# Second expert product turned round: activations as the loaded operand, weight rows moving, the prompt's rows in four column groups

## Chip, core and metric

The kernel runs on one core of a Trainium2 chip, as one launch. The metric is the time on the device in microseconds (us). The kernel before was run three times: 4451.14 us in the median, 4449.66 to 4455.37.

## The reference, cut to what matters

Two layers of a trunk over 128 prompt rows and 1024 sample rows of width 1024. Each layer ends in an expert-choice mixture of 16 experts. It is run once over the prompt's rows and once over the sample's rows:

```python
aff = softmax((xf @ w_router[l]).astype(f32), axis=-1)
cap = EC_CAPACITY * t // N_EXPERTS          # 2 * 1024 // 16 = 128 sample rows, 2 * 128 // 16 = 16 prompt rows
gate, idx = lax.top_k(aff.T, cap)           # each expert takes its own rows
xe = xf[idx]
h = silu(einsum('ecd,edf->ecf', xe, w_e1[l])) * einsum('ecd,edf->ecf', xe, w_e3[l])
ye = einsum('ecf,efd->ecd', h, w_e2[l]) * gate[..., None]
out = zeros_like(xf).at[idx.reshape(-1)].add(ye.reshape(-1, d))
```

The model width D and the expert width FF are both 1024, all in float32. "Second product" is the one with `w_e2`.

## The kernel before, in words

A layer is four stages: front, scan, mixer output and experts. After the second layer a last stage adds the expert output to the residual. The change is in the experts' stage (`experts`), with one more zeroing transfer in the mixer's output and two more columns in a table of constants.

Rows for an expert: 128 sample rows and 16 prompt rows, together CAP = 144. KD = KF = 8 pieces of 128. One pass of the loop over experts e does, on the tensor engine (PE):

- for each of the 8 pieces j of FF, `up_products(j)` (L2559): 16 matmuls, for w1 and w3 and 8 pieces of D each. A 128x128 piece of the weights is loaded and the 144 turned rows `xT` move through it. The result is FF by rows, in the PSUM tile `hb`.
- ScalarE makes the silu (L2602), VectorE the product `hT` (L2711), 128 by 144.
- `down_products(j)` (L2567) follows one piece behind: 8 matmuls. For each piece c of D a 128x128 piece of w2 is loaded and the 144 columns of `hT` move. The sums of the whole expert stay in three PSUM banks, `acc`, as D by rows, that is turned.
- At the end VectorE (L2733, L2734) and ScalarE (L2606, L2607) copy `acc` into `yT` and `yTp`, and in the next expert, after its first up-products, `turn_y` (L2521, L2522) turns them back with nine PE transposes into the PSUM tiles `tr` and `trp`. There the 16 prompt rows stand as 128 pieces of 128 numbers (a row of 1024 is 8 such pieces).
- VectorE's `output` (L2683, L2684) multiplies by the gate into `ye` and `yp`, and GpSimd scatters both into the HBM buffer `moe` with two indirect DMAs that add (L2490): 128 rows of 4 KB, and 128 pieces of 512 B.
- The gathering of the next expert's rows (`turn_x`, L2514, L2515, at j = 6) and the ranking of the affinities for the expert after (VectorE throughout, `sum_picks` L2529 and L2530 and `turn_picks` L2535 and L2536 on PE at the end) run beside it.

`sum_picks` already uses column groups: eight matmuls whose loaded operand has 32 columns, with output partitions 32q to 32q+31 for q = 0 to 3.

The weights of two pieces j (w1, w3 and w2: 3 MB) are in one slot of a ring of three. SP issues the loads when `w_used` of the slot has risen, after the second `down_products` of the slot. PE waits for nothing else than the semaphores written in the code. The count of semaphores starts at 1. A float32 matmul stands in the trace as two MATMUL records, each with its own LDWEIGHTS; a transpose against the identity as one.

Of the kernel before, what the change touches and what calls it, by code (L numbers as in the profile page):

```python
# [18 lines left out]
ALU = mybir.AluOpType  # L19
# [2063 lines left out]
def mixer_output(nc, T, B, l):  # L2083
# [3 lines left out]
    with stage(nc, "mixer", l) as st:  # L2087
# [34 lines left out]
        with st.block() as block:  # L2122
            @block.sync
            def _(sp):
# [24 lines left out]
                for t in range(0, TILES):  # L2149
# [13 lines left out]
                sp.wait_ge(moe_zero, 16 * TILES + 1)  # L2163
# [224 lines left out]
def experts(nc, T, B, l):  # L2388
# [11 lines left out]
    PER_BANK = 512 // CAP  # L2400
    with stage(nc, "ffn", l) as st:
# [17 lines left out]
        picks = st.sb("picks", [P, E_N + 2, 4])  # L2419
        acc, hb = st.ps("acc", [P, 3, 512]), st.ps("hb", [P, 2, 512])  # L2420
        tr, trp = st.ps("tr", [P, D]), st.ps("trp", [P, 512])
        xpT, ypT = trp[:, 0:P], trp[:, P:2 * P]
# [4 lines left out]
        idx_done, turned, xT_done, h_prod, silu_done, h_done, yT_done = (  # L2427
            st.sem(x) for x in ("idx_done", "turned", "xT_done", "h_prod", "silu_done", "h_done", "yT_done"))
        y_turned, y_done, rows_added, passed = (st.sem(x) for x in ("y_turned", "y_done", "rows_added", "passed"))
# [4 lines left out]
        part = lambda c: acc[:, c // PER_BANK, (c % PER_BANK) * CAP:(c % PER_BANK + 1) * CAP]  # L2434
        pieces = lambda name: T[name].rearrange("r (k c) -> (r k) c", c=P)

        def by_piece(b):

            n = min(PER_BANK, KD - b * PER_BANK)
            return slice(b * PER_BANK, b * PER_BANK + n), acc[:, b, 0:n * CAP].rearrange("p (k c) -> p k c", c=CAP)  # L2440

# [13 lines left out]
        with st.block() as block:  # L2455
# [22 lines left out]
            def _(pool):  # L2478
                def gather():
                    for dst, src, k in ((xe, T["xhat"], 0), (xp, pieces("xhat"), 1)):  # L2480
                        at = bass.IndirectOffsetOnAxis(ap=g_idx[:, k:k + 1].bitcast(U32), axis=0)
                        pool.indirect_dma_start(dst[:], None, src, at).then_inc(gathered, 16)  # L2482

                def scatter(e):
# [3 lines left out]
                    for src, dst, k in ((ye, T["moe"], 0), (yp, pieces("moe"), 1)):  # L2488
# [20 lines left out]
            def _(pe):  # L2509
# [40 lines left out]
                def body(e, s, first):  # L2550
# [23 lines left out]
                    if not first:  # L2574
                        turn_y(e - 1)
# [36 lines left out]
            def _(dve):  # L2612
                own, step = dsem, Steps()
                dve.memset(counts[:], 0.0).then_inc(own, step())
                dve.memset(pair[:], 0.0).then_inc(own, step())
                dve.tensor_tensor(later[:], B.masks[:, 1, :], B.ident, ALU.subtract).then_inc(own, step())
# [35 lines left out]
                def rank_picked(e):  # L2652
# [5 lines left out]
                    dve.tensor_copy(picks[:, e, 3:4], slot_p[:, 1:2]).then_inc(own, step())  # L2658

                def index(idx, e, signal):  # L2660
# [3 lines left out]
                    dve.tensor_copy(idx[:], picks[:, e, 0:4:2]).then_inc(own, step())  # L2664
# [29 lines left out]
                index(g_idx, 0, idx_done)  # L2694
# [11 lines left out]
                def body(e, s, first):  # L2706
                    for j in range(KF):
# [3 lines left out]
                        dve.tensor_tensor(hT[:, b, :], en[:, b], hb[:, b, CAP:2 * CAP], ALU.mult).then_inc(h_done, 1)  # L2711
                        if j == 0:
# [4 lines left out]
                            index(g_idx, e + 1, idx_done)  # L2717
# [13 lines left out]
                    dve.wait_ge(w_used[slot_of(e, KF - 1)], fills(e, KF - 1) + 2)  # L2731
                    k, y = by_piece(0)
# [169 lines left out]
```

## Time and profile before

| | |
|---|---|
| three runs, median | 4451.14 us |
| profiled execution | 4446.32 us |
| its span | 4444.3 us |
| PE busy | 3881.5 us, 87% |
| PE weight loads busy | 3009.2 us, 68% |
| VectorE busy | 2144.0 us, 48% |
| ScalarE, GpSimd busy | 975.0 us, 1061.9 us |
| mean granted clock of PE | 0.929 |

The profiled execution has its own time, 2.0 us above its span; the rows below are of this execution. In the digits by slice, each slice is 111 us. The experts' stages are from about 1387 to 2200 us and from about 3570 to 4390 us. A busy PE can still be waiting inside a pipelined matmul; what counts is the distance between the starts of matmuls.

### The profile page before, as it was taken

The numbers are of one execution on the slowest core, as the hardware profiler recorded it, in microseconds if no ns is written. First come the engines' busy times: TensorE is split into PE (matmuls) and PEld (weight loads), VectorE is DVE, ScalarE is ACT, GpSimd is POOL, SyncE is SP. The second block draws the span as 40 slices with busy tenths as digits, with TensorE's granted clock in tenths as the row PEclk, the third lists the DMA queues.
The fourth block names the chain that finished last, engine by engine and source line by source line (L and its number), as shares of the span: only waits on it lengthen the run. The fifth ranks groups of instructions, "written<-read, shape, count | busy, mean of one in ns | idle before, by whom it ended". The sixth has DMA issues, their size and how long they took to land. (4 is left out here: it accounts for less than half of the span.)

```text
span 4444.3 us, 80407 instructions
## 1 busy us (share of the span) xinstructions
PE 3881.5 (87%) x33680; PEld 3009.2 (68%) x33680; DVE 2144.0 (48%) x4904; ACT 975.0 (22%) x1962; POOL 1061.9 (24%) x1092
## 2 busy tenths in 40 slices
PE   4999967888697999999769998788878699999994
PEld 3444546776456999999744445566654389999994
DVE  3335046656465454544453330556646564445544
ACT  2233134444110000000033321444331100000001
POOL 0036034453220100001040450354522100100003
PEclk9999978888898999999889998888889799999997
DMA  7557353331526888888564752334226368888884
GB/s 269 169 188 249 128 131 77 81 69 34 199 97 212 290 284 281 281 294 289 175 229 152 246 196 70 90 80 94 57 55 219 122 228 291 294 279 282 283 291 172
DMA packets 557877, 836.17 MB, mean 188 GB/s; under 512 B 85864, under 2 KB 403368, under 8 KB 551372
## 3 DMA queue, kind: packets, MB, share of 16 engines
q1 hardware_dynamic: 474476, 720.51, 49.8%
q10 hardware_dynamic: 67840, 71.59, 4.9%
q0 software_dynamic: 15200, 38.94, 3.5%
q8 instruction: 266, 4.36, 0.4%
q14 instruction: 95, 0.78, 0.1%
HBM read 698.83 MB, written 132.10 MB: 187 GB/s over the span
## 5 line engine op out<-in xcount | busy, mean ns | idle before, releaser
L2559 PE MATMUL ffn_hb<-ffn_xT,ffn_w 128*128 128x144 f32 x8192 | 1048.5, 286 | 0.0
L2559 PEld LDWEIGHTS ffn_hb<-ffn_xT,ffn_w 128*128 128x128 f32 x8192 | 1019.6, 190 | 2.3 <-issue 1.0
L521 PE MATMUL front_acc<-front_w,front_xmT 128*128 128x512 f32 (+2 forms) x2304 | 877.3, 540 | 18.2 <-DVE front_xmT L782 18.2
L521 PEld LDWEIGHTS front_acc<-front_w,front_xmT 128*128 128x128 f32 x2304 | 436.4, 192 | 445.1 <-issue 418.4
L2567 PE MATMUL ffn_acc<-ffn_hT,ffn_w 128*128 128x144 f32 x4096 | 547.2, 287 | 0.0
L2567 PEld LDWEIGHTS ffn_acc<-ffn_hT,ffn_w 128*128 128x128 f32 x4096 | 518.5, 190 | 6.7 <-issue 6.7
L2602 ACT ACTIVATE ffn_en<-ffn_hb 128x144 f32<-128x144 f32 x256 | 74.5, 291 | 1446.3 <-PE ffn_hb L2559 1446.3
L2482 POOL DMA_INDIRECT ffn_xe<-scratch_xhat,ffn_g_idx x34 | 34.2, 1007 | 1466.9 <-DVEq L2667 1424.7
L2711 DVE TENSOR_TENSOR ffn_hT<-ffn_en,ffn_hb 128x144 f32<-128x144 f32 x256 | 77.8, 304 | 582.6 <-ACT ffn_en L2602 582.2
L2256 PE MATMUL mixer_acc<-mixer_wout,mixer_oT 128*128 128x512 f32 x576 | 256.2, 603 | 3.2 <-DMA mixer_wout<-in_w_out 1.7
L2628 DVE TENSOR_SCALAR_CACHE_REDUCE ffn_junk<-ffn_row,ffn_pair 128x128 f32<-128x128 f32 (+2 forms) x324 | 245.2, 757 | 1.4
L1798 POOL TENSOR_TENSOR scan_prod<-scan_Tb,scan_NB 128x30 f32<-128x30 f32 (+5 forms) x300 | 182.8, 609 | 223.8 <-POOLq L1815 201.0
L591 POOL TENSOR_TENSOR x_res<-x_res,front_wc 128x1536 f32<-128x1536 f32 x18 | 78.3, 4351 | 541.2 <-DMA x_res<-scratch_proj 541.2
L2256 PEld LDWEIGHTS mixer_acc<-mixer_wout,mixer_oT 128*128 128x128 f32 x576 | 110.5, 195 | 136.8 <-issue 132.4
L2627 DVE TENSOR_SCALAR_CACHE_REDUCE ffn_junk<-ffn_row,ffn_pair 128x128 f32<-128x128 f32 (+6 forms) x252 | 187.2, 743 | 4.4
L1351 PE MATMUL scan_ring<-x_res 128*128 128x512 f32 (+1 forms) x400 | 160.5, 535 | 11.2 <-issue 4.3
L1800 POOL TENSOR_TENSOR scan_Tb<-scan_Tb,scan_prod 128x30 f32<-128x30 f32 (+5 forms) x300 | 163.0, 543 | 23.5
L1962 DVE TENSOR_REDUCE scan_top<-x_res 128x1 f32<-128x1152 f32 (+1 forms) x72 | 88.7, 1232 | 143.7 <-ACT x_res L1659 125.7
L1332 PE MATMUL scan_ring<-x_res 128*128 128x64 f32 x1168 | 139.1, 272 | 0.9 <-ACT x_res L1682 0.9
L1332 PEld LDWEIGHTS scan_ring<-x_res 128*128 128x128 f32 x1168 | 136.6, 192 | 1.4 <-ACT x_res L1682 1.2
L649 ACT ACTIVATE front_out<-front_acc 128x512 f32<-128x512 f32 (+1 forms) x90 | 49.7, 553 | 389.9 <-PE front_acc L521 389.9
L1351 PEld LDWEIGHTS scan_ring<-x_res 128*128 128x128 f32 x400 | 68.7, 199 | 96.7 <-ACT x_res L1655 47.7
(334 smaller groups left out, 5141.4 us busy)
## 6 DMA issues: line engine op xcount, KB each, us to landing
ffn_w<-in_w_e SPq DMA_DIRECT2D x384, 1024.0 KB, 9.5
x_res<-in_w_mod SPq DMA_DIRECT2D x40, 1024.0 KB, 5.4
x_res<-scratch_proj SPq DMA_DIRECT2D x36, 768.0 KB, 6.1
scratch_proj<-front_out ACTq DMA_DIRECT2D x90, 256.0 KB, 2.2
ffn_row<-scratch_affT SPq DMA_DIRECT2D x36, 576.0 KB, 4.5
front_w<-in_w_in ACTq DMA_DIRECT2D x8, 2048.0 KB, 12.9
scan_qk<-scratch_qkv SPq DMA_DIRECT2D x16, 1024.0 KB, 10.0
scratch_qkv<-x_res SPq DMA_DIRECT2D x18, 768.0 KB, 3.5
```

The source lines that it names most:

```text
L521: mm = pe.matmul(acc[:, U % 2, 0:size], xmT[:, k, t * P:(t + 1) * P], w[:, n % 2, k, 0:size], start=k == 0, stop=k == KD - 1)
L591: pool.tensor_tensor(x[:, 0], x[:, 0], over(wc[:, p % 2, 0, :], 3), ALU.mult).then_inc(own, step())
L1332: mm = pe.matmul(b[:, P:P + VD], probT[:, k * P:(k + 1) * P], kv[:, h % 2, KEYS_W + (j0 + k) * VD:KEYS_W + (j0 + k + 1) * VD], start=k == ...
L1351: mm = pe.matmul(ring[:, i % 2, 0:size], qT[:, n % 4, :], kv[:, h % 2, k0 + at:k0 + at + size], start=True, stop=True)
L1798: pool.tensor_tensor(x, wide(Tb[:, 0:i, i], n), NB[:, i + 1:32, i].unsqueeze(1).to_broadcast([P, i, n]), ALU.mult).then_inc(own, step())
L1800: pool.tensor_tensor(Tb[:, 0:i, i + 1:32], Tb[:, 0:i, i + 1:32], x, ALU.add).then_inc(own, step())
L1962: dve.tensor_reduce(top[:, c], prob[:, n % 2, 0:w], AX.X, ALU.max).then_inc(own, step())
L2256: mm = pe.matmul(acc[:, t % 2, n * 512:(n + 1) * 512], oT[:, t % 2, k, :], wout[:, k, n * 512:(n + 1) * 512], start=k == 0, stop=k == KD - 1)
L2559: mm = pe.matmul(hb[:, b, i * CAP:(i + 1) * CAP], w[:, r, k, c:c + P], xT[:, s, k, :], start=k == 0, stop=k == KD - 1)
L2567: mm = pe.matmul(part(c), w2[:, r, j % WIDTH, c * P:(c + 1) * P], hT[:, b, :], start=j == 0 and c % PER_BANK == 0, stop=j == KF - 1, skip_ ...
L2627: dve.tensor_scalar(junk[:, 0:a - lo], row[:, lo:a], mine, 0.0, ALU.is_ge, ALU.add, accum_out=counts[:, t, 0:1]).then_inc(own, step())
L2628: dve.tensor_scalar(junk[:, a - lo:hi - lo], row[:, a:hi], mine, 0.0, ALU.is_gt, ALU.add, accum_out=counts[:, t, 1:2]).then_inc(own, step())
```

## The change

`down_products` changes sides. The loaded operand is now `hT`, and what moves are rows of w2. The result stands by rows, untransposed. For the 128 sample rows there are two matmuls for each j, 512 moving columns each, into banks 0 and 1 of `acc`. The 16 prompt rows, padded with zeros to 32 columns of `hT`, are loaded into four column groups: group q multiplies with the quarter q of w2's row (256 moving columns), into output partitions 32q to 32q+31 of bank 2. So partition 32q+n holds the quarter q of prompt row n.

With that the copies to `yT` and `yTp`, `turn_y` and its semaphores go away. VectorE's `output(e)` reads `acc` at the end of expert e, ahead of `rank_picked`, and PE waits for `y_done` ahead of the first `down_products` of the next expert instead of ahead of `turn_x`. The prompt's scatter has 128 pieces of 1 KB; 64 of them are padding, and land in 32 added rows of `moe`, which one more transfer sets to zero.

```diff
@@ mixer_output, SP
                     if t == 0:
                         sp.wait_ge(zeros_l, 2)
+                        sp.dma_start(T["moe"][ROWS:ROWS + 32, :], zeros[0:32]).then_inc(moe_zero, 16)
...
-                sp.wait_ge(moe_zero, 16 * TILES + 1)
+                sp.wait_ge(moe_zero, 16 * (TILES + 1) + 1)
@@ experts, tiles
-        hT = st.sb("hT", [P, 2, CAP])
-        yT, yTp = st.sb("yT", [P, KD, CAP_S]), st.sb("yTp", [P, KD, CAP_P])
-        ye, yp = st.sb("ye", [P, D]), st.sb("yp", [P, P])
+        hT = st.sb("hT", [P, 2, CAP_S + 32])
+        ye, yp = st.sb("ye", [P, D]), st.sb("yp", [P, D // 4])
@@ experts, GpSimd
-                    for src, dst, k in ((ye, T["moe"], 0), (yp, pieces("moe"), 1)):
+                    for src, dst, k in ((ye, T["moe"], 0), (yp, pieces("moe", D // 4), 1)):
@@ experts, PE
-                def turn_y(e):
-
-                    pe.wait_ge(yT_done, e * 2 + 3)
-                    for k in range(KD):
-                        pe.transpose(tr[:, k * P:(k + 1) * P], yT[:, k, :], B.ident)
-                    pe.transpose(ypT, yTp[:].rearrange("p k n -> p (k n)"), B.ident).then_inc(y_turned, 1)
...
                         pe.wait_ge(h_done, e * KF + j + 2)
-                        for c in range(KD):
-
-                            mm = pe.matmul(part(c), w2[:, r, j % WIDTH, c * P:(c + 1) * P], hT[:, b, :], start=j == 0 and c % PER_BANK == 0,
-                                           stop=j == KF - 1, skip_group_check=True)
+                        if j == 0:
+                            pe.wait_ge(y_done, e + 1)
+                        w = w2[:, r, j % WIDTH, :]
+                        for q in range(4):
+                            pe.matmul(acc[32 * q:32 * q + 32, 2, 0:D // 4], hT[:, b, CAP_S:CAP_S + 32], w[:, q * D // 4:(q + 1) * D // 4], start=j == 0,
+                                      stop=j == KF - 1, skip_group_check=True)
+                        for n in range(2):
+                            mm = pe.matmul(acc[:, n, :], hT[:, b, 0:CAP_S], w[:, n * 512:(n + 1) * 512], start=j == 0, stop=j == KF - 1, skip_group_check=True)
...
-                    if not first:
-                        turn_y(e - 1)
...
                         if j == 6:
-                            pe.wait_ge(y_done, e + 1)
                             turn_x(e + 1)
...
-                turn_y(E_N - 1)
@@ experts, ScalarE
-                    act.wait_ge(w_used[slot_of(e, KF - 1)], fills(e, KF - 1) + 2)
-                    for b in (1, 2):
-                        k, y = by_piece(b)
-                        act.activation(yT[:, k, :], y[:, :, 0:CAP_S], ACT.Copy)
-                        ins = act.activation(yTp[:, k, :], y[:, :, CAP_S:], ACT.Copy)
-                    ins.then_inc(yT_done, 1)
@@ experts, VectorE
+                dve.memset(hT[:, :, CAP:], 0.0).then_inc(own, step())
...
+                    dve.tensor_scalar(picks[:, e, 4:5], slot_p[:, 0:1], B.quarters, B.quarter, ALU.mult, ALU.add).then_inc(own, step())
...
-                    dve.wait_ge(y_turned, e + 2)
-                    dve.tensor_scalar(ye[:], tr[:], picks[:, e, 1:2], None, ALU.mult).then_inc(own, step())
-                    dve.tensor_scalar(yp[:], ypT, picks[:, e, 3:4], None, ALU.mult).then_inc(own, step())
+                    dve.wait_ge(w_used[slot_of(e, KF - 1)], fills(e, KF - 1) + 2)
+                    dve.tensor_scalar(ye[:], acc[:, 0:2, :].rearrange("p n c -> p (n c)"), picks[:, e, 1:2], None, ALU.mult).then_inc(own, step())
+                    dve.tensor_scalar(yp[:], acc[:, 2, 0:D // 4], picks[:, e, 3:4], None, ALU.mult).then_inc(own, step())
...
-                            if not first:
-
-                                dve.wait_ge(rows_added, e)
-                                index(s_idx, e - 1, None)
-                                output(e - 1)
...
                     copy_picks(e + 2)
-                    dve.wait_ge(w_used[slot_of(e, KF - 1)], fills(e, KF - 1) + 2)
-                    k, y = by_piece(0)
-                    dve.tensor_copy(yT[:, k, :], y[:, :, 0:CAP_S]).then_inc(own, step())
-                    dve.tensor_copy(yTp[:, k, :], y[:, :, CAP_S:]).then_inc(own, step())
+                    dve.wait_ge(rows_added, e + 1)
+                    index(s_idx, e, 4, None)
+                    output(e)
                     rank_picked(e + 2)
...
-                dve.wait_ge(rows_added, E_N)
-                index(s_idx, E_N - 1, None)
-                output(E_N - 1)
```

## Rows read from the trace of the kernel before

**Rows 1.** The page: busy time by engine, and granted clock in 40 slices

```profile
PE 3881.5 (87%) x33680; PEld 3009.2 (68%) x33680; DVE 2144.0 (48%) x4904; ACT 975.0 (22%) x1962; POOL 1061.9 (24%) x1092
...
PEclk9999978888898999999889998888889799999997
```

**Rows 2.** Busy time by stretch, one expert (columns: stretch, span, engines, PEclk, DMA, GB/s)

```profile
1540.24:1590.70 50.46, 50.46 (x424) 49.90 (x423) 24.70 (x83) 3.29 (x13) 5.19 (x4) 1.00 0.86 287
```

**Rows 3.** The page's costliest groups: the two expert products

```profile
L2559 PE MATMUL ffn_hb<-ffn_xT,ffn_w 128*128 128x144 f32 x8192 | 1048.5, 286 | 0.0
...
L2567 PE MATMUL ffn_acc<-ffn_hT,ffn_w 128*128 128x144 f32 x4096 | 547.2, 287 | 0.0
```

**Rows 4.** Timeline of PE in one expert (start, length, engine, line, records)

```profile
1493.80 1.04 PE L2521 MATMUL ffn_tr<-masks_sb,ffn_yT 128*128 128x128 f32 x8
...
1494.78 4.09 PE L2559 MATMUL ffn_hb<-ffn_xT,ffn_w 128*128 128x144 f32 x32
...
1500.67 4.08 PE L2559 MATMUL ffn_hb<-ffn_xT,ffn_w 128*128 128x144 f32 x32
1504.59 2.12 PE L2567 MATMUL ffn_acc<-ffn_hT,ffn_w 128*128 128x144 f32 x16
1506.55 4.08 PE L2559 MATMUL ffn_hb<-ffn_xT,ffn_w 128*128 128x144 f32 x32
...
1534.97 2.12 PE L2567 MATMUL ffn_acc<-ffn_hT,ffn_w 128*128 128x144 f32 x16
1537.03 0.64 PE L2529 MATMUL ffn_trp<-ffn_sel,ffn_pair 128*32 128x128 f32 x16
1537.48 0.38 PE L2530 MATMUL ffn_trp<-ffn_sel,ffn_pair 128*32 128x128 f32 x2
1537.80 2.23 PE L2567 MATMUL ffn_acc<-ffn_hT,ffn_w 128*128 128x144 f32 x16
1539.86 0.27 PE L2535 MATMUL ffn_trp<-masks_sb,ffn_found 128*128 128x128 f32 x1
1540.07 0.24 PE L2536 MATMUL ffn_trp<-masks_sb,ffn_found 32*128 32x32 f32 x1
1540.24 4.19 PE L2559 MATMUL ffn_hb<-ffn_xT,ffn_w 128*128 128x144 f32 x32
```

**Rows 5.** Timeline of the mixer's output stage: matmuls with 512 moving columns

```profile
1290.18 13.90 PE L2256 MATMUL mixer_acc<-mixer_wout,mixer_oT 128*128 128x512 f32 x32
1303.92 0.27 PE L2271 MATMUL mixer_at<-masks_sb,mixer_af 128*18 128x128 f32 x1
```

**Rows 6.** Timeline of the first front: four column groups, 512 moving columns

```profile
49.24 3.62 PE L498 MATMUL front_macc<-front_w,front_e 128*2 128x512 f32 x32
52.67 3.62 PE L498 MATMUL front_macc<-front_xmT,front_e 128*2 128x512 f32 x32
```

**Rows 7.** Timeline, 0.05 us at the beginning of `sum_picks`

```profile
1537.03 0.32 PE L2529 MATMUL ffn_trp<-ffn_sel,ffn_pair 128*32 128x128 f32 x4
```

**Rows 8.** Timeline of VectorE from the end of an expert

```profile
1540.06 0.56 DVE L2733 COPY ffn_yT<-ffn_acc 128x384 f32<-128x384 f32 x1 [1.68 <-PE ffn_acc L2567]
...
1544.79 0.31 DVE L2711 TENSOR_TENSOR ffn_hT<-ffn_en,ffn_hb 128x144 f32<-128x144 f32 x1 [3.79 <-ACT ffn_en L2602]
...
1545.60 0.17 DVE L2664 CAST ffn_s_idx<-ffn_picks 128x2 int32<-128x2 f32 x1 [0.22 <-DVE ffn_g_idx L2664]
1545.80 1.28 DVE L2683 TENSOR_SCALAR ffn_ye<-ffn_tr,ffn_picks 128x1024 f32<-128x1024 f32 x1
...
1547.00 0.34 DVE L2684 TENSOR_SCALAR ffn_yp<-ffn_trp,ffn_picks 128x128 f32<-128x128 f32 x1
```

**Rows 9.** Timeline of the end of the second layer's experts

```profile
4380.91 0.56 DVE L2733 COPY ffn_yT<-ffn_acc 128x384 f32<-128x384 f32 x1 [1.68 <-PE ffn_acc L2567]
...
4383.31 1.28 DVE L2683 TENSOR_SCALAR ffn_ye<-ffn_tr,ffn_picks 128x1024 f32<-128x1024 f32 x1 [1.11 <-PE ffn_trp L2522]
...
4385.69 1.56 POOL L2490 DMA_INDIRECT scratch_moe<-ffn_ye,ffn_s_idx  x1 [42.95 <-DVEq L2686]
```

More of the change, by code:

```diff
@@ L2399, in experts @@
     PER = KF // WIDTH
-    PER_BANK = 512 // CAP
     with stage(nc, "ffn", l) as st:
@@ L2418, in experts @@
         later = st.sb("later", [P, P])
-        picks = st.sb("picks", [P, E_N + 2, 4])
+        picks = st.sb("picks", [P, E_N + 2, 5])
         acc, hb = st.ps("acc", [P, 3, 512]), st.ps("hb", [P, 2, 512])
         tr, trp = st.ps("tr", [P, D]), st.ps("trp", [P, 512])
-        xpT, ypT = trp[:, 0:P], trp[:, P:2 * P]
+        xpT = trp[:, 0:P]
         found_s, found_p = trp[:, 2 * P:3 * P], trp[0:32, 3 * P:4 * P]
@@ L2426, in experts @@
         w_used = [st.sem(f"w_used{i}") for i in range(RING)]
-        idx_done, turned, xT_done, h_prod, silu_done, h_done, yT_done = (
-            st.sem(x) for x in ("idx_done", "turned", "xT_done", "h_prod", "silu_done", "h_done", "yT_done"))
-        y_turned, y_done, rows_added, passed = (st.sem(x) for x in ("y_turned", "y_done", "rows_added", "passed"))
+        idx_done, turned, xT_done, h_prod, silu_done, h_done = (
+            st.sem(x) for x in ("idx_done", "turned", "xT_done", "h_prod", "silu_done", "h_done"))
+        y_done, rows_added, passed = (st.sem(x) for x in ("y_done", "rows_added", "passed"))
         row_in, ranked, sel_done, summed, copied, picked = (st.sem(x) for x in ("row_in", "ranked", "sel_done", "summed", "copied", "picked"))
@@ L2433, in experts @@
         gathered, scattered = B.gathered, B.scattered
[L2434 to L2440, printed above, removed]
+        pieces = lambda name, n: T[name].rearrange("r (k c) -> (r k) c", c=n)
         def slot_of(e, j):
@@ L2479, in gather @@
                 def gather():
-                    for dst, src, k in ((xe, T["xhat"], 0), (xp, pieces("xhat"), 1)):
+                    for dst, src, k in ((xe, T["xhat"], 0), (xp, pieces("xhat", P), 1)):
                         at = bass.IndirectOffsetOnAxis(ap=g_idx[:, k:k + 1].bitcast(U32), axis=0)
@@ L2658, in rank_picked, with index @@
                     dve.tensor_copy(picks[:, e, 3:4], slot_p[:, 1:2]).then_inc(own, step())
-                def index(idx, e, signal):
+                    dve.tensor_scalar(picks[:, e, 4:5], slot_p[:, 0:1], B.quarters, B.quarter, ALU.mult, ALU.add).then_inc(own, step())
+                def index(idx, e, at, signal):
                     if step.count:
                         dve.wait_ge(own, step.n)
-                    dve.tensor_copy(idx[:], picks[:, e, 0:4:2]).then_inc(own, step())
+                    dve.tensor_copy(idx[:], picks[:, e, 0:at + 1:at]).then_inc(own, step())
                     dve.wait_ge(own, step.n)
@@ L2693, in _ @@
                 rank_picked(0)
-                index(g_idx, 0, idx_done)
+                index(g_idx, 0, 2, idx_done)
                 rank_start(1)
@@ L2710, in body @@
                         dve.wait_ge(silu_done, e * KF + j + 2)
-                        dve.tensor_tensor(hT[:, b, :], en[:, b], hb[:, b, CAP:2 * CAP], ALU.mult).then_inc(h_done, 1)
+                        dve.tensor_tensor(hT[:, b, 0:CAP], en[:, b], hb[:, b, CAP:2 * CAP], ALU.mult).then_inc(h_done, 1)
                         if j == 0:
@@ L2716, in body @@
                             dve.tensor_copy(pair[:, :, 1], B.aff[:, :, e + 2]).then_inc(own, step())
-                            index(g_idx, e + 1, idx_done)
-                            if not first:
-                                dve.wait_ge(rows_added, e)
-                                index(s_idx, e - 1, None)
-                                output(e - 1)
+                            index(g_idx, e + 1, 2, idx_done)
                             dve.wait_ge(row_in, e * 16 + 49)
@@ L2738, in body @@
                     step.restart()
-                    dve.sem_inc(yT_done, 1)
                 turns(dve, body)
-                dve.wait_ge(rows_added, E_N)
-                index(s_idx, E_N - 1, None)
-                output(E_N - 1)
 def last_residual(nc, T, B):
@@ L2833, in host_constants @@
     rope = np.ascontiguousarray(rope.reshape(TILES, P, 2, half).transpose(1, 0, 2, 3))
-    ids = np.zeros((P, TILES + P + 2 + CH + 1), np.float32)
+    ids = np.zeros((P, TILES + P + 2 + CH + 3), np.float32)
     ids[:, :TILES] = np.arange(ROWS).reshape(TILES, P).T
@@ L2838, in host_constants @@
     ids[:, TILES + P + 2:TILES + P + 2 + CH] = np.where(j < CH, j <= np.arange(CH), j - CH >= np.arange(CH))
-    ids[:, -1] = np.arange(P) // CAP_P
+    p = np.arange(P)
+    ids[:, -3] = p // CAP_P
+    ids[:, -2] = np.where(p % 32 < CAP_P, 4, 0)
+    ids[:, -1] = np.where(p % 32 < CAP_P, p // 32, ROWS * 4 + p)
     return {"masks": masks, "rope": rope, "ids": ids}
@@ L2847 @@
            ("gla_la", (ROWS, 2 * GQ)), ("mla_out", (ROWS, 256)), ("keys", (H_MLA, P, 10 * P)), ("vals", (H_MLA, P, 10 * VD)), ("qT", (H_MLA, P, ROWS)), ("scan_f", (ROWS, 768)), ("scan_b", (ROWS, 768)),
-           ("xhat", (ROWS, D)), ("affT", (E_N + 2, ROWS)), ("moe", (ROWS, D))]
+           ("xhat", (ROWS, D)), ("affT", (E_N + 2, ROWS)), ("moe", (ROWS + 32, D))]
 def build(nc, T, last_stage=99):
@@ L2860, in build @@
         B.rope = sb("rope_sb", [P, TILES, 2, ROPE // 2])
-        B.ids = sb("ids_sb", [P, TILES + P + 2 + CH + 1])
+        B.ids = sb("ids_sb", [P, TILES + P + 2 + CH + 3])
         B.dsel = B.ids[:, TILES + P:TILES + P + 2]
         B.half_mask = B.ids[:, TILES + P + 2:TILES + P + 2 + CH]
-        B.piece = B.ids[:, TILES + P + 2 + CH:]
+        B.piece, B.quarters, B.quarter = (B.ids[:, TILES + P + 2 + CH + i:TILES + P + 3 + CH + i] for i in range(3))
         B.zero = sb("zero", [P, 32])
```

## The prediction

> **What bounds the kernel now.** I read the page first. PE is the busiest engine, 87% of the span, and the next one, VectorE, is at 48% [rows 1]. Second, busy time by stretch. One pass of the expert loop, from the first up-product of one expert to that of the next, takes 50.46 us; PE is busy in all of it, at a granted clock of 1.00, while VectorE is busy for 24.70 us and DMA has 0.86 of its engines' time at 287 GB/s [rows 2]. Third, the costliest groups: both expert products have an idle time before them of 0.0 us over 8192 and 4096 records [rows 3]. So in the experts' stage PE never waits for weights, silu or `hT`. What the change is worth there is the difference in PE's own time, as long as no new wait appears. Fourth, PE's timeline within an expert, for the distance from start to start; these distances are the prices below [rows 4].
>
> **Prices of a record.** Each float32 matmul is two records.
> - 144 moving columns: 32 records from 1500.67 to 1504.59, 16 from 1504.59 to 1506.55. Both give 0.1225 us for each record [rows 4].
> - A 128-column transpose: nine records between 1493.80 and 1494.78 are 0.98 us, 0.109 us each [rows 4].
> - 512 moving columns on the whole array: 32 records from 1290.18 to 1303.92, 0.4294 us each [rows 5].
> - 256 moving columns: between 0.109 us at 128 and 0.429 us at 512 a straight line gives 0.216 us.
> - Four column groups: 32 records with 512 columns from 49.24 to 52.67 are 3.43 us, which is 8 times 0.429: four records run in the time of one [rows 6]. With 32 loaded columns as here, 16 records of `sum_picks` take 0.45 us, four rounds of 0.109 us and 0.01 us more [rows 4]. Four of these start within the first 0.05 us [rows 7].
>
> **The second product.** Before: 16 records of 0.1225 us are 1.96 us for each j. After: four full records are 4 x 0.4294 = 1.718 us; the four groups are eight records in two rounds, 2 x 0.216 = 0.432 us. Together 2.150 us, 0.19 us more. Eight j make +1.52 us for an expert. The reason can be counted in columns: 8 x 144 = 1152 before, 1024 + 256 = 1280 after, since one round of groups takes as long as its 256 columns although it holds only 64 rows' worth of results.
>
> **Going between the full array and the groups.** PE's timeline shows what this costs, around `sum_picks`. The 16 records of L2567 ahead of it take 2.06 us to the next start instead of 1.96: 0.10 us going in. The two records of L2530 take 0.32 us instead of 0.218: 0.10 us going out. The 16 records behind take 2.06 us instead of 1.96: another 0.10 us, for the first loads that nothing could cover [rows 4]. With the 0.01 us of the first round and some 0.02 us by which the last of four groups starts and ends behind the first [rows 7], a trip there and back costs 0.33 us. It isn't a cost of `sum_picks` itself: from 1539.86 to 1540.24 one full transpose (0.109 us) and one tiny one of 32 rows take 0.38 us, and the up-products behind them run 4.19 us long instead of 4.08 [rows 4], again some 0.3 us for a trip. The check is the whole pass: 384 records x 0.1225 + 18 transposes x 0.109 + 6 rounds x 0.109 + 0.17 for `turn_picks` = 49.8 us, and two trips make it 50.5, against 50.46 measured [rows 2].
>
> The Trainium skill speaks against the change here: its page TensorEngine Tiling (Array Packing), section Key Properties, says that changing the tiling mode, other than changing the tile within one, drains the engine. It gives no duration; by this rule, which the trace's 0.33 us bears out, the new kernel drains twice for each j.
>
> Today each expert has this trip once; after the change each j has one, because the up-products on both sides use the full array. At j = 7 the groups follow `sum_picks`, which is already in groups of 32, so that one trip serves both. That makes seven new trips, 2.31 us, and 0.02 us at the eighth: +2.33 us for an expert. In the first expert of each layer `sum_picks(1)` stands ahead of `down_products(0)` as well: one trip less, -0.7 us in all. The bounds: below, 0.23 us if the long matmul behind the groups hides the loads (-22 us in all); above, 0.34 us (+2 us), and some 10 us more if the trips next to `sum_picks` don't merge.
>
> On how well groups overlap, the page TensorE: Matmul & The Clock Gate, section Measured speedup vs the span model, gives 3.07 times for four row groups and 2.38 for three column groups, where the rows here give 4 at 512 columns and 3.8 at 128. By the page's 3.07 the eight group records would take 8 x 0.216 / 3.07 = 0.56 us instead of 0.43, an estimate of +34 us over the kernel. The sum keeps the rows of this kernel, which have the same four output groups.
>
> **What goes away.** `turn_y` is 0.98 us of PE [rows 4], in the loop 15 times for each layer: -29.4 us. The copies to `yT` and `yTp` lie beside PE's work and are worth nothing in the loop. At the end of each layer's stage they are not covered: the copy begins at 4380.91, `ye` only at 4383.31, and the scatter follows [rows 9]. After the change the index (0.17 us, `ye` 0.20 us behind its start [rows 8]) begins at about 4380.91 and `ye` at about 4381.1: 2.2 us earlier, less 0.14 us because `yp` now has 256 columns. Between 0.34 us at 128 columns and 1.28 us at 1024 [rows 8], 256 come to 0.48 us. So -4.1 us for two layers, or 0 if what follows waits for something else.
>
> **What moves.** `output(e)` goes to the end of expert e. VectorE waits there for `rows_added`, that is for the scatter of e-1, issued some 40 us earlier. Then come the index, `ye` (1.28) and `yp` (0.48), done about 2.2 us after 1540.06, and `rank_picked` behind it, about 0.7 us. Queued behind them is the next expert's first `hT`, which before starts at 1544.79 because it waits for the silu [rows 8]. 1.8 us of cover are left; it costs nothing. PE's new wait for `y_done` is at `down_products(0)`, two up-products (7.8 us) behind the end of the last; 6 us of cover. GpSimd still gathers first and scatters then, so both scatters are issued at about the same time as now; the prompt's scatter writes as many pieces, of 1 KB. With the pass at about 53 us instead of 50.46 the same weights need a smaller share than 0.86 of the DMA engines. One more zeroing transfer of 128 KB in the mixer's stage goes to an SP queue ahead of the larger ones there: 0 to 0.5 us. One memset and one small operation of about 0.1 us each delay VectorE at the beginning of each layer's stage, where it works alone: +0.3 us in all.
>
> **The sum.** 32 x (1.52 + 2.33) = 123.2, less 0.7, less 29.4, less 4.1, plus 0.3: +89 us. Against the profiled execution, 4446.3 us, that is 4536. The median of the runs is 4.8 us above it, so I predict 4540 us, 2.0% slower. A pass goes from 50.46 to 50.46 + 3.85 - 0.98 = 53.3 us.
>
> **Rivals.**
> - *Trips cost nothing between these matmuls.* If the groups' drain and loads were hidden behind the 256 and 512 columns, 32 x 2.33 - 0.7 = 74 us fall away: +15 us, about 4466. For it: the rows show the trip only next to matmuls of 32 to 144 columns. Against: the 0.10 us going in and 0.10 going out stand between starts, and no column count changes that.
> - *Overlap as the page has it, or poorer.* With groups at 3.07 times: about 4575. With none at all: 8 x 0.216 - 0.432 = 1.30 us for each j, 256 times, +332 us: about 4872. Against: [rows 4, 6].
> - *Faster than before.* The mechanism: the groups run while the full matmuls of the same j stream, with no change of mode between, so that they take no time of their own. Then 74 + 256 x 0.432 = 185 us fall away from the sum: -95 us, about 4356. It decides from the point at which a j costs less than 1.96 + (29.4 + 4.1) / 256 = 2.09 us, which even free trips (2.15) don't reach. Against: everything between L2567 and L2529 [rows 4].
> - *A new wait*, for `y_done` or through VectorE's queue. Each us by which it were late beyond its cover would cost 32 us. The covers of 1.8 and 6 us speak against it; with 1 us it would be about 4572.
>
> **Chances.** The sum as it stands, with the bounds of a trip: 0.76. Free trips 0.08; overlap of 3.07 times 0.06, none 0.02; faster 0.03; a new wait 0.05. The likeliest gives 4540. The range goes from 4505 (the loads hidden, and some more of the trip) to 4575 (the page's overlap, or 1 us of waiting): it holds the sum's case, the 3.07 and most of the new wait. A measurement of this kernel tells about 0.2% (9 us) from no change: slower 0.95, the same 0.02, faster 0.03.
>
> **What the profile after would show.** A pass of about 53.3 us, PE still without idle time. In it, for each j, full records 0.43 us apart, eight group records in 0.43 us, and about 0.3 us lost in going in and out: 2.48 us from the first group record to the next up-product plus what stands ahead of it. At j = 7 no gap between `sum_picks` and the groups. `ye` about 2.2 us earlier against the last matmul of a stage. Wrong would be: group records that start one behind the other; a pause ahead of the first `down_products` with VectorE as its releaser; or a changed share of DMA with PE waiting for weights.

## The result and the profile after

The changed kernel takes 4538.73 us in the median of four runs (4537.85 to 4543.40), the kernel before 4453.26 us in four (4449.66 to 4455.65). The ratio is 1.0196, with a 95% interval of 1.0180 to 1.0212: slower by 85 us, where the prediction had 89 and a time of 4540. The profiled execution took 4539.11 us, its span is 4537.3 us.

The page, busy time by engine and the granted clock, against [rows 1]:

```profile
PE 3968.9 (87%) x32368; PEld 2712.3 (60%) x32368; DVE 2146.1 (47%) x4878; ACT 943.4 (21%) x1834; POOL 1054.6 (23%) x1092
...
PEclk9999978888889999999989998888879799999997
```

PE has 1312 records fewer and is busy 87 us longer. Weight loads are busy 297 us less, and that bought nothing. One pass of the expert loop in the view by stretch, against [rows 2]:

```profile
1550.51:1603.84 53.33, 53.33 (x382) 40.75 (x382) 24.44 (x82) 2.32 (x8) 5.18 (x4) 1.00 0.84 281
```

53.33 us instead of 50.46, PE busy in all of it at a clock of 1.00, DMA at 0.84 instead of 0.86. PE's timeline in that pass and the end of the one before it, to be read against [rows 4]:

```profile
1547.11 0.64 PE L2515 MATMUL ffn_trp<-ffn_sel,ffn_pair 128*32 128x128 f32 x16
1547.57 0.27 PE L2516 MATMUL ffn_trp<-ffn_sel,ffn_pair 128*32 128x128 f32 x1
1547.58 0.42 PE L2555 MATMUL ffn_acc<-ffn_w,ffn_hT 128*32 128x256 f32 x3
1547.68 0.27 PE L2516 MATMUL ffn_trp<-ffn_sel,ffn_pair 128*32 128x128 f32 x1
1547.79 0.59 PE L2555 MATMUL ffn_acc<-ffn_w,ffn_hT 128*32 128x256 f32 x5
1548.32 1.98 PE L2558 MATMUL ffn_acc<-ffn_w,ffn_hT 128*128 128x512 f32 x4
1550.14 0.27 PE L2521 MATMUL ffn_trp<-masks_sb,ffn_found 128*128 128x128 f32 x1
1550.34 0.24 PE L2522 MATMUL ffn_trp<-masks_sb,ffn_found 32*128 32x32 f32 x1
1550.51 8.11 PE L2545 MATMUL ffn_hb<-ffn_xT,ffn_w 128*128 128x144 f32 x64
1558.55 0.64 PE L2555 MATMUL ffn_acc<-ffn_w,ffn_hT 128*32 128x256 f32 x8
1559.12 1.98 PE L2558 MATMUL ffn_acc<-ffn_w,ffn_hT 128*128 128x512 f32 x4
1560.94 4.08 PE L2545 MATMUL ffn_hb<-ffn_xT,ffn_w 128*128 128x144 f32 x32
1564.95 0.64 PE L2555 MATMUL ffn_acc<-ffn_w,ffn_hT 128*32 128x256 f32 x8
1565.52 1.98 PE L2558 MATMUL ffn_acc<-ffn_w,ffn_hT 128*128 128x512 f32 x4
1567.35 4.08 PE L2545 MATMUL ffn_hb<-ffn_xT,ffn_w 128*128 128x144 f32 x32
```

One j, from up-product to up-product, goes from 1560.94 to 1567.35: 6.41 us. Before it was 1500.67 to 1506.55, 5.88 us [rows 4]. In the j of the changed kernel the up-products take 4.01 us to the first group record instead of 3.92; the groups 0.57, which is two rounds of 0.216 and 0.14 us more; the four full records 1.83, which is 4 x 0.429 and 0.11 more. Also to be seen: at j = 7 three group records start at 1547.58, within 0.01 us of the first record of L2516. By the code that matmul writes column group 0 alone, and the three would be the groups 1 to 3. No new wait shows: no row has an idle time ahead of it. The extra times at the changes between the full array and the groups are called steps or seams below; the steps of one trip there and back are its cost.

VectorE at the end of an expert, against [rows 8], and the end of the second layer's stage, against [rows 9]:

```profile
1550.42 1.28 DVE L2665 TENSOR_SCALAR ffn_ye<-ffn_acc,ffn_picks 128x1024 f32<-128x1024 f32 x1 [1.56 <-PE ffn_acc L2558]
1551.62 0.48 DVE L2666 TENSOR_SCALAR ffn_yp<-ffn_acc,ffn_picks 128x256 f32<-128x256 f32 x1
...
1555.06 0.30 DVE L2693 TENSOR_TENSOR ffn_hT<-ffn_en,ffn_hb 128x144 f32<-128x144 f32 x1 [2.28 <-ACT ffn_en L2588]
```

```profile
4475.96 0.27 PE L2521 MATMUL ffn_trp<-masks_sb,ffn_found 128*128 128x128 f32 x1
...
4476.24 1.28 DVE L2665 TENSOR_SCALAR ffn_ye<-ffn_acc,ffn_picks 128x1024 f32<-128x1024 f32 x1 [1.56 <-PE ffn_acc L2558]
...
4478.74 1.56 POOL L2483 DMA_INDIRECT scratch_moe<-ffn_ye,ffn_s_idx  x1 [43.63 <-DVEq L2668]
```

`hT` still waits for ScalarE (2.28 us), so `output` is covered. At the end of the stage the scatter follows 2.78 us behind the start of L2521. Before, L2535, the same transpose, started at 4380.71 and the scatter at 4385.69 [rows 9], 4.98 us:

```profile
4380.71 0.27 PE L2535 MATMUL ffn_trp<-masks_sb,ffn_found 128*128 128x128 f32 x1
```

### The profile page after: what moved, and what is told of

Read it like the earlier page. It is cut to its first block and busy times, and to the rows that moved or that the text cites. A ratio compares the mean times of both kernels' runs of the same rounds, so it can differ in the third digit from the quotient of the medians.

```text
span 4537.3 us, 77625 instructions
## 1 busy us (share of the span) xinstructions
PE 3968.9 (87%) x32368; PEld 2712.3 (60%) x32368; DVE 2146.1 (47%) x4878; ACT 943.4 (21%) x1834; POOL 1054.6 (23%) x1092
## 5 line engine op out<-in xcount | busy, mean ns | idle before, releaser
L2558 PE MATMUL ffn_acc<-ffn_w,ffn_hT 128*128 128x512 f32 x1024 | 507.8, 618 | 0.0
L2558 PEld LDWEIGHTS ffn_acc<-ffn_w,ffn_hT 128*128 128x128 f32 x1024 | 173.4, 189 | 227.9 <-issue 227.9
L2555 PE MATMUL ffn_acc<-ffn_w,ffn_hT 128*32 128x256 f32 x2048 | 169.3, 391 | 0.0
L1332 PEld LDWEIGHTS scan_ring<-x_res 128*128 128x128 f32 x1168 | 136.7, 193 | 1.4 <-ACT x_res L1682 1.2
L2655 DVE TENSOR_SCALAR ffn_xT<-ffn_tr,scale,shift 128x128 f32<-128x128 f32 x272 | 89.8, 403 | 91.4 <-PE ffn_trp L2508 91.3
```

The costliest lines, as they stand in the source:

```text
L1332: mm = pe.matmul(b[:, P:P + VD], probT[:, k * P:(k + 1) * P], kv[:, h % 2, KEYS_W + (j0 + k) * VD:KEYS_W + (j0 + k + 1) * VD], start=k == ...
L2555: pe.matmul(acc[32 * q:32 * q + 32, 2, 0:D // 4], hT[:, b, CAP_S:CAP_S + 32], w[:, q * D // 4:(q + 1) * D // 4], start=j == 0, stop=j == K ...
L2558: mm = pe.matmul(acc[:, n, :], hT[:, b, 0:CAP_S], w[:, n * 512:(n + 1) * 512], start=j == 0, stop=j == KF - 1, skip_group_check=True)
L2655: dve.tensor_scalar(xT[:, s, k, 0:CAP_S], tr[:, k * P:(k + 1) * P], B.scale[:, 1, 1, k:k + 1], B.shift[:, 1, 1, k:k + 1], ALU.mult, ALU.ad ...
```

## The experiments

A pass below is the time from the first up-product record of one expert to that of the next, the same from the second expert on in every trace but that of experiment 10. Where a time has no interval it is one execution; single times of one kernel lie up to 11 us from their median (the kernel before: 4442 to 4461 in 15 runs), while its pass repeats to 0.01 us. So the pass tells small things apart and the time doesn't. The kernel before was run again beside each four experiments: 4452.76 us in the median of 13 beside 1 to 4, 4453.41 of 15 beside 5 to 8, and 4448.82 of 13 beside 9 to 12. The ratios are against these runs.

### 1. Two j's groups together

```diff
-                        for q in range(4):
-                            pe.matmul(acc[32 * q:32 * q + 32, 2, 0:D // 4], hT[:, b, CAP_S:CAP_S + 32], w[:, q * D // 4:(q + 1) * D // 4], ...)
+                        for i in (j - 1, j) if j % 2 else ():
+                            for q in range(4):
+                                pe.matmul(acc[32 * q:32 * q + 32, 2, 0:D // 4], hT[:, i % 4, CAP_S:CAP_S + 32], w2[:, r, i % WIDTH, q * D // 4:(q + 1) * D // 4], ...)
```

> The changed kernel with the column groups of two j issued together, at the odd j, from four buffers of hT; same matmuls, four new trips fewer for each expert. Theory (a trip between the full array and the column groups costs 0.33 us wherever it stands): 4 x 0.33 x 32 = 42 us less than the changed kernel, less 0.7 us because in the first expert of a layer the groups no longer follow the sums of picks: about 4497. A pass of 52.0 us. Rival (the loss is in the columns or in the groups' own records, not in the trips): no change, 4539.

Measured: 4493.38 us in the median of four, ratio to the kernel before 1.0096 (1.0079 to 1.0113); pass 51.99 us. Four trips fewer are 53.33 - 51.99 = 1.34 us, 0.335 each.

```profile
1500.60 4.08 PE L2545 MATMUL ffn_hb<-ffn_xT,ffn_w 128*128 128x144 f32 x32
1504.61 1.07 PE L2556 MATMUL ffn_acc<-ffn_w,ffn_hT 128*32 128x256 f32 x16
1505.61 1.98 PE L2559 MATMUL ffn_acc<-ffn_w,ffn_hT 128*128 128x512 f32 x4
1507.43 4.08 PE L2545 MATMUL ffn_hb<-ffn_xT,ffn_w 128*128 128x144 f32 x32
1511.35 1.88 PE L2559 MATMUL ffn_acc<-ffn_w,ffn_hT 128*128 128x512 f32 x4
1513.07 4.08 PE L2545 MATMUL ffn_hb<-ffn_xT,ffn_w 128*128 128x144 f32 x32
```

A j with groups and one without stand side by side in this timeline of PE. Without, the up-products take 3.92 us and the four full records 1.72; with, 4.01 and 1.82, and 16 group records take 1.00 = 4 x 0.216 + 0.14. The same matmuls, and only the steps at the seams are gone.

### 2. All groups at j = 7

`hT` is kept for eight j, w2 has a ring of seven slots of its own, and the 64 group records follow the sums of picks.

```diff
+                        for i in range(KF) if j == KF - 1 else ():
+                            for q in range(4):
+                                pe.matmul(acc[32 * q:32 * q + 32, 2, 0:D // 4], hT[:, i, CAP_S:CAP_S + 32], w2[:, slot2_of(e, i), i % WIDTH, q * D // 4:(q + 1) * D // 4], ...)
```

> The changed kernel with all 64 group records of an expert issued at j = 7, behind the sums of picks, with hT kept for eight j and w2 in a ring of its own of seven slots; no new trips are left. Theory: 7 x 0.33 x 32 = 74 us less than the changed kernel, plus 0.7: about 4466, which is still some 12 us slower than the kernel before, because the columns alone cost 1.52 us for an expert and the turning back gives 0.98. A pass of 51.0 us. Rival (the trips explain all of the loss): at or below the kernel before, 4453 or less.

Measured: 4461.57 us in the median of ten, ratio 1.0022 (1.0013 to 1.0032); pass 50.98 us. Seven trips are 2.35 us, 0.336 each. What stays is 50.98 - 50.46 = 0.52 us an expert: 1.52 for the columns and 0.02, less 0.98 of `turn_y`, is 0.56. The trips explain most of the loss but not all; with none of the new ones left the change is still slower.

### 3. One column group instead of four

```diff
-                            pe.matmul(acc[32 * q:32 * q + 32, 2, 0:D // 4], ...)
+                            pe.matmul(acc[0:32, 2, 0:D // 4], ...)
```

> The changed kernel with all four quarters of the prompt's product put into column group 0, so that only 32 of the 128 output partitions of the prompt's part are used (the prompt's result is left out in the other three). Same records, same loads, same trips. Theory (four groups run side by side, and one group's records one after the other): 8 x 0.216 instead of 2 x 0.216 us for each j, 1.30 us x 256 = 332 us more than the changed kernel: about 4871. Rival (the overlap is only in how the trace models starts): 4539 as before.

Measured: 4867.84 us; pass 63.55 us.

```profile
1502.30 1.91 PE L2555 MATMUL ffn_acc<-ffn_w,ffn_hT 128*32 128x256 f32 x8
1504.15 1.98 PE L2558 MATMUL ffn_acc<-ffn_w,ffn_hT 128*128 128x512 f32 x4
```

The eight group records now take 1.85 us to the next start instead of 0.57. The overlap of four groups is real, and whole: per j the difference is 1.28 us, against 1.30 from eight records one after the other instead of two rounds.

### 4. Without the prompt's second product

```diff
-                        for q in range(4):
-                            pe.matmul(acc[32 * q:32 * q + 32, 2, 0:D // 4], ...)
...
-                    dve.tensor_scalar(yp[:], acc[:, 2, 0:D // 4], picks[:, e, 3:4], None, ALU.mult).then_inc(own, step())
```

> The changed kernel without the prompt's second product (its rows get zeros). Theory: 0.432 us of groups and seven trips of 0.33 us fall away: 8 x 32 x 0.432 + 7 x 32 x 0.33 = 184 us less than the changed kernel, about 4354; a pass of 47.6 us, PE without idle time. Rival (at this pace the weights come too late): the same weights in 47.6 us instead of 53.3 need 281 x 53.3 / 47.6 = 315 GB/s, more than any stretch of the two kernels shows; then PE waits for DMA and the pass stays near 49 to 50 us, about 4400 to 4430.

Measured: 4345.43 us; pass 47.53 us. By stretch, one pass:

```profile
1530.97:1578.50 47.53, 47.53 (x319) 39.06 (x318) 24.04 (x81) 2.33 (x8) 5.18 (x4) 1.00 0.93 302
```

PE is busy throughout, so the weights still come in time; the pass moved 302 GB/s, not 315. The rival falls, and with it any thought that the weights limit the slower kernels. Its premise, that no stretch shows more than 315 GB/s, holds for whole passes alone: in the changed kernel the 8.04 us from 1550.51 to 1558.55 moved 362 GB/s.

### 5 and 6. A trip put into the kernel before, and its control

```diff
+                        pe.matmul(acc[0:32, 2, 480:512], hT[:, b, 0:32], w2[:, r, j % WIDTH, 0:32], start=j == 0, stop=False, skip_group_check=True)
                         for c in range(KD):
```

The control has `acc[:, 2, 480:512]` and `hT[:, b, 0:128]`: the full array.

> The kernel before with one matmul more ahead of each of its down-products: 32 loaded columns, 32 moving, into column group 0 (32 unused columns of the third bank; two records). It puts a trip into each j of the kernel before and nothing else. Theory: 7 x 0.33 us for an expert plus eight times two short records (about 0.06 us together): 7 x 32 x 0.33 + 256 x 0.06 = 89 us more than the kernel before, about 4542. Rival (short records are all there is to pay): +15 us, about 4468.

> The same with 128 loaded columns instead of 32, so that PE stays on the full array: the control for the run with 32. Theory: no trip; two records each at least as far apart as a load of 128 columns takes, 0.107 us by the first record behind a trip: 256 x 0.21 = 55 us more than the kernel before, about 4508. A pass of 50.46 + 1.7 = 52.2 us without the 0.10 us steps in and out. Rival (any odd matmul between the streams costs a drain): as much as or more than with 32 loaded columns.

Measured: 4538.29 us with 32 loaded columns, pass 53.15; 4508.07 with 128, pass 52.25. The two timelines of PE:

```profile
1506.67 4.08 PE L2559 MATMUL ffn_hb<-ffn_xT,ffn_w 128*128 128x144 f32 x32
1510.68 0.25 PE L2565 MATMUL ffn_acc<-ffn_w,ffn_hT 128*32 128x32 f32 x2
1510.86 2.23 PE L2568 MATMUL ffn_acc<-ffn_hT,ffn_w 128*128 128x144 f32 x16
```

```profile
1506.82 4.08 PE L2559 MATMUL ffn_hb<-ffn_xT,ffn_w 128*128 128x144 f32 x32
1510.74 0.30 PE L2565 MATMUL ffn_acc<-ffn_w,ffn_hT 128*128 128x32 f32 x2
1510.88 2.21 PE L2568 MATMUL ffn_acc<-ffn_hT,ffn_w 128*128 128x144 f32 x16
1512.92 4.08 PE L2559 MATMUL ffn_hb<-ffn_xT,ffn_w 128*128 128x144 f32 x32
```

With 32 columns the step in is there (4.01 us instead of 3.92); with 128 it isn't. One matmul with 32 loaded and 32 moving columns in each j costs the kernel before as much as the whole change does, 85 us.

The control isn't free either. Its pass is 1.79 us longer than before, 0.224 for each j, where the run with 32 columns has 2.69, 0.336. The two short records take 0.14 us to the next start, and the 16 records behind them 2.04 us instead of 1.96. So most of the step behind a trip also stands behind a short record on the full array. This fits the prediction's reading of it, a load that nothing covers. Keeping so small a matmul on the full array saves the difference of the two runs, 0.11 us for each j, and not the whole trip.

### 7. Half the moving columns

```diff
-                            pe.matmul(acc[32 * q:32 * q + 32, 2, 0:D // 4], hT[:, b, CAP_S:CAP_S + 32], w[:, q * D // 4:(q + 1) * D // 4], ...)
+                            pe.matmul(acc[32 * q:32 * q + 32, 2, 0:D // 8], hT[:, b, CAP_S:CAP_S + 32], w[:, q * D // 4:q * D // 4 + D // 8], ...)
```

> The changed kernel with 128 moving columns in each group instead of 256 (the second half of each quarter of the prompt's product is left out). Theory: a round takes 0.109 us instead of 0.216 and a trip stays 0.33 us: 256 x 0.214 = 55 us less than the changed kernel, about 4484. Rival (a trip's cost grows or falls with the length of the records beside it): the step into the first full record differs from 0.309 us less the round by more than 0.02 us.

Measured: 4485.83 us, pass 51.62: 1.71 us less, 0.214 for each j as expected.

```profile
1505.81 0.43 PE L2555 MATMUL ffn_acc<-ffn_w,ffn_hT 128*32 128x128 f32 x8
1506.16 1.98 PE L2558 MATMUL ffn_acc<-ffn_w,ffn_hT 128*128 128x512 f32 x4
```

0.35 us is two rounds of 0.109 and 0.13; the seams don't depend on how long the records are.

### 8. One trip taken out of the kernel before

```diff
-                    pe.transpose(slot_p, found[0:32, P:2 * P], B.ident[0:32, 0:32]).then_inc(picked, 1)
+                    pe.transpose(trp[:, 3 * P:4 * P], found[:, P:2 * P], B.ident).then_inc(picked, 1)
...
+                dve.memset(found[:, P:2 * P], 0.0).then_inc(own, step())
```

> The kernel before with the second transpose of the picks done over 128 rows instead of 32, so that it stays on the full array: one of the two trips of each expert goes. Theory: 0.38 us from the first transpose's start to the up-products plus the 0.10 us behind them become 2 x 0.109 us: 0.27 us for each of 34 transposes, 9 us less than the kernel before, about 4444. Rival (a trip that is caused by 32 rows instead of 32 columns, or by the short record, is not one of this kind): no change, 4453.

Measured: 4442.85 us in the median of 11 against 4453.41 in 15, ratio 0.9979 (0.9969 to 0.9988); pass 50.20 instead of 50.46.

```profile
1537.67 0.27 PE L2535 MATMUL ffn_trp<-masks_sb,ffn_found 128*128 128x128 f32 x1
1537.78 0.27 PE L2536 MATMUL ffn_trp<-masks_sb,ffn_found 128*128 128x128 f32 x1
1537.89 4.09 PE L2559 MATMUL ffn_hb<-ffn_xT,ffn_w 128*128 128x144 f32 x32
```

The edit leaves the 128 loaded columns as they are and takes 128 rows instead of 32. A transpose of four times the data is cheaper, because the small one stood alone in its mode: the two transposes take 0.22 us to the up-products instead of 0.38 [rows 4], and there is 0.10 us less behind them. So going to 32 rows is a trip too, and the rival falls. This version beats both kernels.

### 9 and 10. How much cover the moved work has

```diff
                     dve.wait_ge(w_used[slot_of(e, KF - 1)], fills(e, KF - 1) + 2)
+                    for _ in range(3):     # 6 in the second
+                        dve.tensor_scalar(junk[:], acc[:, 0:2, :].rearrange("p n c -> p (n c)"), picks[:, e, 1:2], None, ALU.mult).then_inc(own, step())
+                        dve.wait_ge(own, step.n)
```

> The changed kernel with three more passes of VectorE over the sample's product (1.28 us each and a wait, about 4 us together) ahead of ye at the end of each expert. The prediction gave VectorE 1.8 us of cover and the wait for y_done 6 us. Theory: what counts is PE's cover: the next expert's first hT would begin at about 1556.9 instead of 1555.1, and down_products(0) wants it at 1558.55, so PE waits for nothing: 4539, pass 53.3 us. Rival (the 1.8 us are the cover): 2.2 us x 31 = 68 us more, about 4607.

> The same with six more passes, about 8.1 us. Theory: the first hT begins at about 1560.9 and is there at 1561.2, 2.7 us later than PE wants it: 2.7 us x 31 = 84 us more than the changed kernel, about 4622, with the wait ahead of down_products(0) and VectorE's hT as its releaser. Rival (late by all that is over 1.8 us): 6.3 x 31 = 195 us, 4734.

Measured: with three, 4537.26 us and the pass of 53.33 to the hundredth. With six, 4662.91 us and a pass of 57.66, 4.33 us longer where 2.7 was expected. That is the longer of two lengths. Of the 28 passes from the second expert on, 22 take 57.6 to 57.8 us and six take 55.97 or 55.98, 2.64 more than the changed kernel. The timeline of PE shows both parts of a long pass:

```profile
1553.46 8.11 PE L2545 MATMUL ffn_hb<-ffn_xT,ffn_w 128*128 128x144 f32 x64
1564.14 0.64 PE L2555 MATMUL ffn_acc<-ffn_w,ffn_hT 128*32 128x256 f32 x8 [2.58 <-DVE ffn_hT L2696]
1564.71 3.63 PE L2558 MATMUL ffn_acc<-ffn_w,ffn_hT 128*128 128x512 f32 x4
1568.18 4.08 PE L2545 MATMUL ffn_hb<-ffn_xT,ffn_w 128*128 128x144 f32 x32
```

and the view by stretch of the same places:

```profile
1561.30:1564.14 2.84, 0.27 (x3) 0.05 (x1) 2.56 (x8) 0.29 (x1) 0.00 (x0) 1.00 0.89 341
...
1564.71:1568.18 3.47, 3.47 (x8) 1.52 (x5) 2.48 (x9) 0.00 (x0) 2.32 (x3) 0.52 0.33 77
```

The wait is as large as expected: 10.68 us instead of 8.04 to the first down-product, 2.64. Behind it the granted clock is 0.52, so for nearly all of that stretch the lower of the two levels, 1.2 GHz, and four full records take 3.47 us instead of 1.83. That is another 1.64, and 2.64 + 1.64 = 4.28 of the 4.33 us. In a short pass the wait is the same, 10.68 us to the first down-product, but the granted clock stays at 1.00 and the four full records behind it take 1.82 us:

```profile
1497.49 8.11 PE L2545 MATMUL ffn_hb<-ffn_xT,ffn_w 128*128 128x144 f32 x64
1508.17 0.64 PE L2555 MATMUL ffn_acc<-ffn_w,ffn_hT 128*32 128x256 f32 x8 [2.57 <-DVE ffn_hT L2696]
1508.74 1.98 PE L2558 MATMUL ffn_acc<-ffn_w,ffn_hT 128*128 128x512 f32 x4
1510.56 4.08 PE L2545 MATMUL ffn_hb<-ffn_xT,ffn_w 128*128 128x144 f32 x32
```

So the wait is there in every pass, and the lower clock in most of them. What decides which pass gets it no run here shows.

### 11. Groups behind the full matmuls

The two loops of a j change places.

> The changed kernel with the four column groups behind the two full matmuls of each j instead of ahead of them. For j = 0 to 6 nothing but the order changes. At j = 7 the groups no longer follow the sums of picks, so that these have a trip of their own again. Theory: one trip of 0.336 us more for each expert: 32 x 0.336 = 11 us more than the changed kernel, 4550, pass 53.67 us. Rival (trips next to each other don't merge anyway, or the order within a j matters): 4539, or a different distance for the other j.

Measured: 4536.09 us in the median of four (4527.10 to 4538.83), ratio 1.0191 (1.0171 to 1.0211), pass 53.23 us: no 11 us more. The expectation overlooked a seam. The timeline of PE at the end of an expert:

```profile
1498.10 0.64 PE L2557 MATMUL ffn_acc<-ffn_w,ffn_hT 128*32 128x256 f32 x8
1498.56 0.62 PE L2515 MATMUL ffn_trp<-ffn_sel,ffn_pair 128*32 128x128 f32 x16
```

The sums of picks now follow the groups of j = 6 without a step (0.46 us for eight records whose two rounds take 0.43), so one merger is lost and one gained. The number of trips is nine in both orders, and the pass differs by 0.10 us. Neither the theory's number nor the rival's reason (no mergers) was right: trips merge on either side of the sums of picks.

The 0.10 us stand at two places, where a transpose now comes first behind the groups. One is `turn_x`:

```profile
1538.16 1.09 PE L2507 MATMUL ffn_tr<-masks_sb,ffn_xe 128*128 128x128 f32 x8
...
1539.20 4.09 PE L2545 MATMUL ffn_hb<-ffn_xT,ffn_w 128*128 128x144 f32 x32
```

Nine transposes take 1.04 us, which is 0.06 more than 9 x 0.109, where the step behind a trip is 0.10 elsewhere. The other is `turn_picks`: from L2521 to L2522 it takes 0.26 us instead of the 0.20 of the changed kernel, again about 0.06 and not 0.10. Twice some 0.05 us less is the 0.10.

### 12. All groups at j = 7, and the full transpose

> All groups at j = 7 (the run with the groups deferred, 4462) and the full transpose of the picks (9 to 10 us less than the kernel before) together. Theory: the two trips are independent: 34 x 0.27 = 9 us less than with the groups deferred alone, 4452, no different from the kernel before; pass 50.72 us. It would show that the new orientation with a single trip left for each expert reaches the old one with two, and not the old one with one (4443). Rival: less than additive, 4456 to 4462.

Measured: 4454.90 us in the median of ten, ratio 1.0009 (0.9999 to 1.0019); pass 50.72 us as expected, 0.26 below the 50.98 of the second experiment. The trips add up. By the time, the new orientation at its best here only draws level with the kernel before; by the pass it is still 0.26 us longer (50.72 against 50.46). Against the kernel before with the same transpose (experiment 8, 50.20), the difference is 0.52 us, as in experiment 2.

## Why the prediction was right

| step | predicted, us | measured, us |
|---|---|---|
| second product without seams, per j | 2.15 | 2.15 (experiment 1: 1.72 full, and 16 group records less 8, 1.00 - 0.57 = 0.43) |
| a trip | 0.33 | 0.335 (experiment 1), 0.336 (2) |
| pass | 53.3 | 53.33 |
| `ye` and the scatter at the end of a stage | 2.06 earlier | 2.20 earlier (4.98 less 2.78) |
| `yp` with 256 columns | 0.48 | 0.48 |
| experts' stages, both layers | +89.0 | +88.6 |

The last row can be read from the traces. Before, the first layer's stage goes from its first up-product at 1387.30 to its last scatter at 2200.82; after, from 1388.32 to 2246.17. That is 44.3 us more. The second layer's: 3572.17 to 4385.69, and 3620.90 to 4478.74: 44.3 again. The spans differ by 93.0 us; the other 4.4 lie outside these stages, 1.0 ahead of the first and 3.4 between the two. They can't be put down to the change: the first up-product of the twelve kernels of the experiments, whose code ahead of it is the same but for a memset or a zeroing transfer, lies anywhere from 1384.3 to 1393.3 us, and the stretch between the two stages takes 1367.0 to 1379.0 us in them (before 1371.4, after 1374.7). The medians differ by 85.5 us, on the other side of 89. So the time agrees with the prediction to within what runs scatter, and the passes are what proves its steps. That 4540 and 4538.73 lie 1 us apart is in part luck.

**Costing nothing where it should.** Weights: no row waits for them, down to a pass of 47.53 us. `output` at the end of an expert: covered. The 1.8 us of cover that the prediction gave was VectorE's own; PE first waits when VectorE is about 5 us later than it is (experiments 9 and 10), so the statement was safe but its number wasn't the one that decides. "Each us late costs 32 us" was too small as well: 2.64 us late cost about 4.3 in 22 of 28 passes, because of the clock, and 2.64 in the other six.

**The merger at j = 7.** The prediction had one trip for the sums of picks and the groups, and took 0.02 us for it. In the profile after, three group records even start beside L2516. From 1547.11 to 1548.32 the sums and groups take 1.21 us; their rounds alone are 4 x 0.109 + 2 x 0.109 + 2 x 0.216 = 1.09.

**A slip in what the profile was to show.** The prediction gave 2.48 us from the first group record to the next up-product, and what stands ahead of it on top. Its own 2.15 + 0.33 already contains the 0.10 ahead. The trace has 2.40 us, from 1564.95 to 1567.35, and 0.09 ahead. The sum has each part once and isn't touched.

**The rivals.** Free trips (4466): the steps stand in every j, and experiment 2, which takes the new trips away, lands at 4462. No overlap: experiment 3. Poorer overlap: by the 3.07 times of the Trainium skill's TensorE: Matmul & The Clock Gate, Measured speedup vs the span model, an estimate for the groups of a j is 0.56 us. The 0.57 us of the profile after looks like it, but experiment 1 tells them apart: eight more group records add 0.43 us, so 0.14 of the 0.57 is the trip's. Faster than before: it needed a j of less than 2.09 us; the best that the runs show is 2.15, and experiments 2 and 12 confirm that this isn't enough.

The rule that spoke against the change, in the Trainium skill's TensorEngine Tiling (Array Packing), Key Properties, is that a change of mode drains the engine. The trace agrees: a matmul in another mode has a step ahead of it whatever its size (0.09 to 0.10 us, experiments 5 and 7), and there is none where the mode stays (experiments 1, 6 and 11).

## What to carry to other kernels

Where PE is the bound, count moving columns times records first: turning a product round changed 1152 columns a j into 1280, and fewer, longer records with less weight loading (40.75 us a pass instead of 49.90) gave nothing, because the moving columns set the pace already (0.109 us a record at 128 of them, 0.1225 at 144) and not the loads. Then count how often the stream goes between the full array and column or row groups: each trip cost 0.34 us here on top of the records in the groups, whatever their length, so gather such matmuls, or pad a lone small one to the full array. Work taken off PE at the edges (nine transposes an expert) has to pay for both.

## What the runs showed of the hardware

- A trip has its parts at fixed places: about 0.10 us ahead of the first group record, some 0.14 us within and behind the groups, and 0.10 us behind the first full record. They are the same to about 0.01 us with groups of 32, 128 and 256 moving columns and next to full records of 144 and 512. Behind the groups a transpose of 128 columns has 0.06 us in place of the last 0.10 (experiment 11).
- A short record on the full array (128 loaded, 32 moving columns) has no step ahead of it, but 0.08 us behind the first record that follows (experiment 6).
- Behind a stall of 2.6 us in an otherwise full stream the granted clock was 0.52 over 3.5 us, which cost 1.6 us more; PE had been busy at 1.00 ahead of the stall. These are the figures of one pass of experiment 10; 22 of its 28 passes are as long. Behind the same stall in the other six the records kept their full pace.
- A transpose over 32 rows took longer, with what is around it, than one over 128: the two transposes of the picks took 0.38 us and left 0.10 behind them, against 0.22 and nothing with both on the full array.
- A record in column group 0 of one tile and records of another matmul in groups 1 to 3 start within 0.02 us of each other, though they read other operands and write another bank.
